# A hybrid decoder step on eight cores: fused two-operation LayerNorms, evictions ahead of moments, transfers placed anew, the last tile ended in halves

## The chip, the cores and the metric

The kernel runs on one Trainium2 chip, the same program on all eight cores, each with its own eighth of the data. The metric is the device time in microseconds (us) of the slowest core. Each core has a TensorE (PE) for matmuls, a VectorE (DVE), a ScalarE (ACT), a GpSimd (POOL), a SyncE queue (SP) that issues most transfers, and 16 DMA engines that carry them out.

## The reference: what is computed

One decoder layer for 8 prompts of 2048 tokens (one prompt to a core) and 128 single-token samples (16 to a core), width 1024. The first half of the layer (an SSM mixer and a gated MLP mixer, merged by sigmoid gates into `merged`) is not touched by the change, except where it overlaps the first LayerNorm. What matters here is the rest:

```python
mix = merged @ w_out + b_out
x1 = layer_norm(DN_ALPHA * x + mix, ln1_g, ln1_b)
ff = jnp.square(jax.nn.relu(x1 @ w_up + b_up)) @ w_down + b_down
ple = jax.nn.sigmoid(x1 @ w_ple_gate + b_ple_gate) * (p @ w_ple)
x2 = layer_norm(DN_ALPHA * x1 + ff + ple, ln2_g, ln2_b)
```

`layer_norm` is (x - mean) * rsqrt(var + eps) * g + b over the 1024 columns. `w_up` is 1024x4096, `w_down` 4096x1024.

## The kernel before

Tokens lie on partitions in tiles of 128 rows by 1024 columns (`strm`, f32). The blocks part takes four blocks of tokens one after the other: blocks 0 to 2 have four tiles (512 tokens), block 3 has four and a fifth of the 16 samples (528 tokens; `strms`). The order of every engine's instructions is written by hand; semaphores (`wait_ge` on a mark such as `at("dve", "wev", bi, c, h)`) are the only links.

For each block TensorE runs: the transposes of x1 (`turn`), the up projection in 8 groups of 4 slices (`mi` 0 to 31) with matmuls of 512 columns (264 twice in block 3), then `w_out` of the next block, then the down projection in 8 groups `(h, kg)`: h is the half of the output columns, kg a quarter of the 4096 hidden rows. Between the tiles of a down group it runs the gate pieces `(h, c)` (`branch`), placed by `down_order`: `{c: piece}` puts the piece behind tile c of that group. In block 3 the tiles of a group go in the order 4, 0, 1, 2, 3 (`LAST`). A piece needs the bias sum (`pgb`) of the piece before it in block 3, and the product (`pl`) of the one two before. Block 3 runs the groups of h=0 only; its half h=1 comes at the end, tile by tile over all 32 slices, from `wlast`, 4 MB of `w_down` held in SBUF (the 16 samples are done for both halves in the groups of h=0, so the first of these needs `wlast` too). The tile c of h=1 waits until VectorE has evicted the same bank (`downps` 3, 0, c).

VectorE does for each block: the squares of the relu (`hid`), one per slice, and between them, one step per slice, the second LayerNorm of the block before (`ln2`: `down_out`, the moments, `ln2_norm`) and `pre` (alpha*x + b_out on the freshly loaded x); then `ln1_stats` (evict both halves of w_out, then moments), then `ln1` and `residual` around the pieces of the down projection. GpSimd turns variances into 1/sqrt (`rstd`: `lrs[..., 1:2]`). A LayerNorm is three instructions over 1024 columns: subtract and multiply with two per-row scalars (`ts`, line 600), times g (`tt`, line 595), plus b (`tt`, line 595). After block 3 comes a tail: VectorE evicts and normalises the five tiles, SP stores them.

SP's queue is in order. For every block it passes 16 slots `cg`; a slot loads one group of weights into the ring (`load_group`: four transfers of 256 KB into 9 slots; it waits until TensorE has finished the group `cg` of this block), and around it are stores of the block before (`store`, which wait for `ln2`), loads of x for the block after (`load_x`, which wait for the store's completion), and in block 3 the `wlast` transfers.

Line numbers that the text uses: 595 `tt`, 600 `ts`, 604 `stt`, 620 `stats`, 624 `aggr`, 546 and 548 `rstd` on GpSimd, 414 ring transfers, 432 `store`, 448 `wlast`, 1472 every matmul, 1804 the transposes.

## Time and profile before

| | us |
|---|---|
| median of 3 timed runs | 1043.86 (1042.13 to 1044.78) |
| profiled execution, slowest core (4), its span | 1048.6 |
| profiled execution, the other cores | 1034.3 to 1046.9 |
| TensorE busy on core 4 | 942.0 (90%) |
| VectorE busy on core 4 | 703.2 (67%) |

The profile is of one execution, its time is the span of its slowest core; nothing of that execution is known around the span. It is 0.45% above the median of the timed runs. The times in the views are microseconds from the start of the span of the core named. A number in brackets at the end of a row is idle time of that engine just before, with what ended it.

### The profile page before, as it was taken

The page shows a single profiled execution, that of the slowest core. Times are in us where ns is not written, and L with a number is a line of the kernel's source. Part 1 is how long each engine was busy: PE and PEld are TensorE (multiplying, and loading weights), DVE is VectorE, ACT ScalarE, POOL GpSimd, SP SyncE. Part 2 cuts the span into 40 slices and gives each one's busy share as a digit, 9 for nine tenths or more (in the row PEclk, how much of TensorE's full clock was granted, in tenths as well). Part 3 has the DMA queues.
Part 4 walks back from the last instruction along what each step waited for, and adds up shares of the span by engine and source line. Part 5 has one row for each costly group of instructions (what it writes and reads, how often), then busy time and mean ns, then how long its engine had stood idle before and what let it go on. Part 6 is the DMA issues. An engine that isn't in the chain of part 4 may idle for free.

```text
span 1048.6 us, 17840 instructions; the slowest of 8 cores (1034.3 to 1048.6 us)
## 1 busy us (share of the span) xinstructions
PE 942.0 (90%) x5661; PEld 483.2 (46%) x5746; DVE 703.2 (67%) x1149; ACT 310.2 (30%) x461; POOL 104.6 (10%) x174
## 2 busy tenths in 40 slices
PE   2589867689989999799999999999998999988995
PEld 0345435355455445644444444444443445754442
DVE  6888778893465656645774596854776874855476
ACT  4345564454432212333100242001331002542100
POOL 2006440000000020000100110100100100100000
PEclk9899988898999999999999999999999999999998
DMA  9999998403727885277354468233493334694101
GB/s 130 167 130 122 103 121 114 70 22 63 114 57 144 158 101 61 75 217 231 101 161 121 121 194 258 74 120 99 131 277 118 104 97 102 177 311 146 31 3 80
DMA packets 98511, 131.72 MB, mean 126 GB/s; under 512 B 6899, under 2 KB 88691, under 8 KB 97846
## 3 DMA queue, kind: packets, MB, share of 16 engines
q1 hardware_dynamic: 80790, 93.81, 30.1%
q0 software_dynamic: 17632, 36.78, 27.8%
q8 instruction: 49, 0.80, 0.3%
q14 instruction: 40, 0.33, 0.1%
HBM read 156.48 MB, written 27.64 MB: 176 GB/s over the span
## 4 chain that ended last, share of the span: by engine, by line
PE 68%; DVE 13%; DMA 8%; issue 6%; ACT 2%; POOL 1%; DVEq 0%; SPq 0%; POOLq 0%; ACTq 0%
PE psa L1472 47%; PE psb L1472 20%; DMA ring<-sc_w_up 3%; DMA Wu<-w_in 2%; DMA xJ<-xT 2%; DVE k L595 2%; DVE strm L595 2%; DVE lst L620 1%; ACT CAp L1246 1%; PE psa L1804 1%; DVE strm L604 1%; DVE pgt L595 1%; DMA o_y<-strm 1%; DMA strm<-x_tok 1%; DVE psa L604 1%
## 5 line engine op out<-in xcount | busy, mean ns | idle before, releaser
L1472 PE MATMUL psa<-x1T,ring 128*128 128x512 bf16 (+1 forms) x1264 | 228.4, 338 | 7.6 <-DMA ring<-sc_w_up 5.6
L1472 PE MATMUL psb<-ring,hid 128*128 128x512 bf16 x876 | 199.6, 379 | 1.5 <-issue 0.3
L1472 PEld LDWEIGHTS psa<-x1T,ring 128*128 128x128 bf16 x1280 | 121.0, 98 | 114.6 <-issue 15.2
L595 DVE TENSOR_TENSOR hid<-rl 128x512 bf16<-128x512 f32 (+1 forms) x160 | 93.9, 587 | 78.6 <-ACT rl L1249 76.4
L1249 ACT ACTIVATE rl<-psa,cst 128x512 f32<-128x512 f32 (+1 forms) x160 | 96.7, 605 | 143.2 <-PE psa L1472 137.6
L1472 PEld LDWEIGHTS psb<-ring,hid 128*128 128x128 bf16 x896 | 86.5, 98 | 104.1 <-issue 2.8
L1249 ACT ACTIVATE pgt<-pgt 128x512 f32<-128x512 f32 (+1 forms) x34 | 21.4, 629 | 274.6 <-DVE pgt L595 274.6
L1249 ACT ACTIVATE sig<-psa,bhalf 128x512 f32<-128x512 f32 (+1 forms) x100 | 60.2, 605 | 135.7 <-PE psa L1472 120.3
L1472 PE MATMUL psa<-xJ,Wgb 128*128 128x512 bf16 (+1 forms) x312 | 63.0, 343 | 3.8 <-DVE T L604 3.4
L1472 PE MATMUL psa<-xJ,Wub 128*128 128x512 bf16 (+1 forms) x158 | 36.0, 391 | 32.0 <-DMA xJ<-xT 30.1
L1472 PE MATMUL psa<-xJ,Wga 128*128 128x512 bf16 (+1 forms) x315 | 61.5, 337 | 2.5 <-DVE yT L604 2.3
L1472 PE MATMUL psa<-Wpg,x1T 128*128 128x512 bf16 (+1 forms) x265 | 63.2, 384 | 0.4
L604 DVE SCALAR_TENSOR_TENSOR mgt<-sig,psa 128x512 f32<-128x512 f32 (+1 forms) x60 | 35.1, 584 | 42.1 <-PE psa L1472 35.1
L595 DVE TENSOR_TENSOR pgt<-psa,bpg 128x512 f32<-128x512 f32 (+1 forms) x34 | 23.5, 690 | 52.7 <-PE psa L1472 52.3
L546 POOL TENSOR_SCALAR lrs<-lmv 128x1 f32<-128x1 f32 (+1 forms) x34 | 13.0, 381 | 411.2 <-DVE lmv L624 411.2
L1472 PE MATMUL psa<-Wout,merged 128*128 128x512 bf16 (+1 forms) x204 | 45.3, 388 | 5.0 <-DVE strm L604 4.6
L620 DVE BATCH_NORM_STATS2 lst<-strm 128x6 f32<-128x512 f32 x64 | 44.4, 693 | 5.7 <-DVE strm L604 0.5
L1472 PEld LDWEIGHTS psa<-xJ,Wgb 128*128 128x128 bf16 x320 | 30.9, 99 | 28.1 <-issue 6.2
L1472 PEld LDWEIGHTS psa<-xJ,Wga 128*128 128x128 bf16 x320 | 31.2, 98 | 26.8 <-issue 2.3
L1472 PEld LDWEIGHTS psa<-Wpg,x1T 128*128 128x128 bf16 (+1 forms) x272 | 26.0, 98 | 31.9 <-issue 2.1
L595 DVE TENSOR_TENSOR strm<-strm,bg 128x1024 f32<-128x1024 f32 x32 | 39.1, 1223 | 2.1
L1472 PEld LDWEIGHTS psa<-xJ,Wub 128*128 128x128 bf16 x160 | 17.2, 111 | 48.9 <-issue 40.0
(203 smaller groups left out, 1202.2 us busy)
## 6 DMA issues: line engine op xcount, KB each, us to landing
ring<-sc_w_up SPq DMA_DIRECT2D x128, 256.0 KB, 5.5
ring<-sc_w_down SPq DMA_DIRECT2D x112, 256.0 KB, 4.1
sc_w_up<-w_up POOLq DMA_DIRECT2D x8, 1024.0 KB, 24.5
sc_w_down<-w_down POOLq DMA_DIRECT2D x16, 512.0 KB, 13.2
strm<-x_tok SPq DMA_DIRECT2D x16, 512.0 KB, 8.1
o_y<-strm SPq DMA_DIRECT2D x16, 512.0 KB, 6.6
wlast<-sc_w_down SPq DMA_DIRECT2D x4, 1024.0 KB, 11.5
xJ<-xT POOLq DMA_DIRECT2D x3, 1024.0 KB, 22.4
```

Source lines behind the costliest of these rows:

```text
L546: pool(g.tensor_scalar(out=lrs[0:p, s_, c, 0:1], in0=lmv[0:p, s_, c, 1:2], scalar1=EPS, scalar2=None, op0=ALU.add).then_inc(pool_done, 1))
L595: did(v.tensor_tensor(out=out, in0=a, in1=b, op=op).then_inc(dve_done, 1))
L604: did(v.scalar_tensor_tensor(out=out, in0=a, scalar=s, in1=b, op0=op0, op1=op1).then_inc(dve_done, 1))
L620: did(v.bn_stats(out=out, in_=a).then_inc(dve_done, 1))
L1246: act(s.activation(out=out, in_=a, func=AF.Copy).then_inc(act_done, 1))
L1249: act(s.activation(out=out, in_=a, func=f, **kw).then_inc(act_done, 1))
L1472: return t.matmul(out, lhsT=lhsT, rhs=rhs, start=start, stop=stop, **kw)
L1804: j = t.transpose(PSH[k % 2][:, c * 128:c * 128 + p], x1b_half(bi, c, k // 4)[0:p, (k % 4) * 128:(k % 4) * 128 + 128], identb[0:p, 0:p])
```

## The change

Six edits, none in what is computed:

1. Both LayerNorms use two instructions of `scalar_tensor_tensor`: (x - mean) * g, then (..) * rstd + b. The first waits only for the mean; the wait on GpSimd's rstd stands ahead of the second. As x now lacks the factor rstd when `residual` reads it, GpSimd computes alpha*rstd (`ln1a`) and `residual` uses it.
2. `ln1_stats` of blocks 1 to 3 is taken apart: each half of a tile is evicted (`wout_ev`), and after each eviction one half of a tile's moments, or a `pre`, is done. `pre` of the next block stands at slices 22, 26 and 30 for tiles 0 to 2; tile 3 follows the first eviction, tile 4 the fourth.
3. SP stores and loads of x come one slot earlier (slots 2 to 5 and 3 to 6).
4. `wlast` comes in 16 transfers of 256 KB between the ring transfers of slots 4, 5, 7 and 8 of block 3, with a semaphore for each quarter, not in four of 1 MB at slots 1 to 4 with one semaphore for all.
5. `down_order` of block 3: the two pieces of the sample tile, which stood in one group, are apart, and the last piece, (1, 3), moves from group (0, 2) into group (0, 3), behind tile 0.
6. The last tile: its second half on TensorE is done as two quarters of 256 columns (`downq`), the moments of that tile in four pieces, the last LayerNorm instruction and the store in two halves.

```diff
-    return [((0, 0), {0: (0, 4), 2: (1, 4), 3: (0, 0)}), ((0, 1), {0: (0, 1), 1: (0, 2), 2: (0, 3), 3: (1, 0)}),
-            ((0, 2), {0: (1, 1), 1: (1, 2), 2: (1, 3)}), ((0, 3), {})]
+    return [((0, 0), {0: (0, 4), 2: (0, 0)}), ((0, 1), {0: (0, 1), 1: (0, 2), 2: (0, 3), 3: (1, 0)}),
+            ((0, 2), {0: (1, 4), 2: (1, 1), 3: (1, 2)}), ((0, 3), {0: (1, 3)})]
...
+                    if last is not None:
+                        kk = 8 * last + 2 * i
+                        sp.dma_start(out=wlast[:, kk:kk + 2, :], in_=wsc["w_down"][128 * kk:128 * kk + 256, 512:1024].rearrange("(a p) n -> p a n", p=128)).then_inc(ld_last[last], 16)
...
-                    if bi and 3 <= cg <= 6:
-                        store(bi - 1, cg - 3)
-                    if bi and 4 <= cg <= 7 and bi < 3:
-                        sp.wait_ge(out_y[cg - 4], 16 * bi)
-                        load_x(bi + 1, cg - 4)
-                        if bi == 2 and cg == 6:
+                    if bi and 2 <= cg <= 5:
+                        store(bi - 1, cg - 2)
+                    if bi and 3 <= cg <= 6 and bi < 3:
+                        sp.wait_ge(out_y[cg - 3], 16 * bi)
+                        load_x(bi + 1, cg - 3)
+                        if bi == 2 and cg == 5:
                             load_x(3, 4)
                     if gi < len(GROUPS):
-                        load_group()
-
-                    if bi == 3 and 1 <= cg <= 4:
-                        if cg == 1:
-                            sp.wait_ge(pe_done, at("pe", "xt", 3, 7))
-                        sp.dma_start(out=wlast[:, 8 * cg - 8:8 * cg, :], in_=wsc["w_down"][1024 * cg - 1024:1024 * cg, 512:1024].rearrange("(a p) n -> p a n", p=128)).then_inc(ld_last, 16)
+                        load_group({4: 0, 5: 1, 7: 2, 8: 3}.get(cg) if bi == 3 else None)
...
-            for c in LAST:
+            for c in LAST[:4]:
                 store(3, c)
-            for c in range(4):
+            for h in range(2):
+                hs = slice(h * 512, h * 512 + 512)
+                sp.wait_ge(dve_done, at("dve", "ln2h", h))
...
+                if which == "ln1":
+
+                    g.wait_ge(pool_done, pool.n)
+                    pool(g.tensor_scalar(out=lrs[0:p, 0, c, 0:1], in0=lrs[0:p, 0, c, 1:2], scalar1=ALPHA, scalar2=None, op0=ALU.mult).then_inc(pool_done, 1))
+                    pool.mark("ln1a", bi, c)
...
+            def wout_ev(bi, c, h):
+
                 p = TILES[bi][c]
                 x = tile_strm(bi, c)
-                for h in range(2):
-                    hs = slice(h * 512, h * 512 + 512)
-                    v.wait_ge(pe_done, at("pe", "wout", bi, c, h))
-                    for q in range(0, 128 if c == 4 else 32, 32):
-                        stt(x[0:p, hs], PS[(2 if bi else 4) + h][q:q + p, :], 0.25, x[0:p, hs], ALU.mult, ALU.add)
-                    dve.mark("wev", bi, c, h)
...
+            def ln1_half(bi, c, h):
+
+                p = TILES[bi][c]
+                stats(lst[0:p, 0, c, h * 6:h * 6 + 6], tile_strm(bi, c)[0:p, h * 512:h * 512 + 512])
+                if h:
+                    aggr(lmv[0:p, 0, c, :], lst[0:p, 0, c, :].rearrange("p (h s) -> p h s", h=2))
+                    dve.mark("ln1aggr", bi, c)
+
...
-                stt(x, x, ALPHA, bdn[0:p, :], ALU.mult, ALU.add)
+                v.wait_ge(pool_done, at("pool", "ln1a", bi, c))
+                stt(x, x, lrs[0:p, 0, c, 0:1], bdn[0:p, :], ALU.mult, ALU.add)
...
-                    v.wait_ge(pool_done, at("pool", "ln1", bi, c))
-                    ts(x, x, lmv[0:p, 0, c, 0:1], lrs[0:p, 0, c, 1:2], ALU.subtract, ALU.mult)
-                    yield
                     if bi == 0 and c == 0:
                         v.wait_ge(ld_ln1, 32)
-                    tt(x, x, g1[0:p, :], ALU.mult)
+                    stt(x, x, lmv[0:p, 0, c, 0:1], g1[0:p, :], ALU.subtract, ALU.mult)
                     yield
                     if c == 0:
                         v.wait_ge(pe_done, at("pe", "wout", bi, len(TILES[bi]) - 1, 1))
+                    v.wait_ge(pool_done, at("pool", "ln1", bi, c))
                     for h in range(2):
                         hs = slice(h * 512, h * 512 + 512)
-                        tt(x1b_half(bi, c, h)[0:p], x[:, hs], b1[0:p, hs], ALU.add)
+                        stt(x1b_half(bi, c, h)[0:p], x[:, hs], lrs[0:p, 0, c, 1:2], b1[0:p, hs], ALU.mult, ALU.add)
...
-                v.wait_ge(pool_done, at("pool", "ln2", bi, c))
-                ts(x, x, lmv[0:p, 1, c, 0:1], lrs[0:p, 1, c, 1:2], ALU.subtract, ALU.mult)
-                yield
                 if (bi, c) == (0, 0):
                     v.wait_ge(ld_ln2, 32)
-                tt(x, x, g2[0:p, :], ALU.mult)
-                yield
-                tt(x, x, b2[0:p, :], ALU.add)
+                stt(x, x, lmv[0:p, 1, c, 0:1], g2[0:p, :], ALU.subtract, ALU.mult)
+                yield
+                v.wait_ge(pool_done, at("pool", "ln2", bi, c))
+                if (bi, c) == (3, 3):
+
+                    for h in range(2):
+                        hs = slice(h * 512, h * 512 + 512)
+                        stt(x[:, hs], x[:, hs], lrs[0:p, 1, c, 1:2], b2[0:p, hs], ALU.mult, ALU.add, lag=h)
+                        dve.mark("ln2h", h)
+                else:
+                    stt(x, x, lrs[0:p, 1, c, 1:2], b2[0:p, :], ALU.mult, ALU.add)
...
-                    if mi in (23, 26, 28, 30, 31) and done < todo:
+                    if mi in (22, 26, 30) and done < todo:
...
-                    ln1_stats(bi + 1, c)
+                    for h in range(2):
+                        wout_ev(bi + 1, c, h)
+                        if (c, h) == (0, 0):
+                            pre(bi + 1, 3)
+                        elif (c, h) == (1, 1) and todo == 5:
+                            pre(bi + 1, 4)
+                        else:
+                            next(moments1)
...
-                before = {(0, 0): 10, (0, 1): 3, (0, 2): 3}
+                before = {(0, 0): 7, (0, 1): 2, (0, 2): 2}
...
+            x = tile_strm(3, 3)
+            for q in range(2):
+                qs_ = slice(512 + 256 * q, 768 + 256 * q)
+                v.wait_ge(pe_done, at("pe", "downq", q))
+                tt(x[:, qs_], PS[q][:, 0:256], x[:, qs_], ALU.add)
+                stats(sgs[:, 12 + 6 * q:18 + 6 * q], x[:, qs_])
+            aggr(lmv[:, 1, 3, :], sgs[:, 0:24].rearrange("p (h s) -> p h s", h=4))
+            dve.mark("ln2aggr", 3, 3)
+            for _ in ln2_norm(3, 3):
+                pass
 
...
-                        if c == 4 and kg == 0:
-                            t.wait_ge(ld_last, 64)
+                        if c == 4:
+                            t.wait_ge(ld_last[kg], 64)
...
-                    for c in range(4):
+                    for c in range(3):
                         bank = PS[4 + c]
                         t.wait_ge(dve_done, at("dve", "downps", bi, 0, c))
                         for k in range(32):
                             j = mm(bank, hid[:, k, c * 128:c * 128 + 128], wlast[:, k, :], k == 0, k == 31)
                         done(j, "down", bi, 1, c)
+                    t.wait_ge(dve_done, at("dve", "pl", 3, 1, 3))
+                    for q in range(2):
+                        for k in range(32):
+                            j = mm(PS[q][:, 0:256], hid[:, k, 384:512], wlast[:, k, 256 * q:256 * q + 256], k == 0, k == 31)
+                        done(j, "downq", q)
     return nc
```

## Rows read from the trace of the kernel before

**Rows 1.** The page: its head and part 1.

```profile
span 1048.6 us, 17840 instructions; the slowest of 8 cores (1034.3 to 1048.6 us)
...
PE 942.0 (90%) x5661; PEld 483.2 (46%) x5746; DVE 703.2 (67%) x1149; ACT 310.2 (30%) x461; POOL 104.6 (10%) x174
```

**Rows 2.** TensorE's waits from 430 us on, core 4: total, times, longest.

```profile
PE psa L1472 <- DMA ring<-sc_w_up: 5.6, 10, 1.5
PE psa L1472 <- DVE strm L604: 4.6, 6, 2.4
```

**Rows 3.** The same view of core 0.

```profile
PE psa L1472 <- DVE strm L604: 3.9, 6, 1.8
PE psa L1472 <- DMA ring<-sc_w_up: 3.4, 5, 2.1
```

**Rows 4.** Timeline, start of block 0, core 4: start, duration, engine, instruction.

```profile
439.04 0.44 PE L1804 MATMUL psa<-identb,merged 128*128 128x128 bf16 x5 [1.02 <-DVE merged L595]
```

**Rows 5.** Timeline, w_out of block 3, core 4.

```profile
794.12 1.23 DVE L604 SCALAR_TENSOR_TENSOR strm<-strm,bo 128x1024 f32<-128x1024 f32 x1 [1.95 <-DMA strm<-x_tok]
...
798.01 4.16 PE L1472 MATMUL psa<-Wout,merged 128*128 128x512 bf16 x12 [2.37 <-DVE strm L604]
```

**Rows 6.** Stretches of core 4: length, busy time by engine, PEclk, DMA share, GB/s.

```profile
888.00:956.00 68.00, 63.54 (x534) 46.82 (x534) 44.07 (x89) 30.75 (x64) 4.53 (x8) 1.00 0.75 219
800.00:805.00 5.00, 4.78 (x18) 1.99 (x17) 2.55 (x5) 0.00 (x0) 0.79 (x2) 0.74 0.01 2
920.00:925.00 5.00, 4.83 (x42) 3.77 (x43) 3.96 (x7) 2.40 (x5) 0.00 (x0) 1.00 1.04 311
```

**Rows 7.** Timeline, the pieces of the sample tile in block 3, core 4.

```profile
964.28 2.27 DVE L595 TENSOR_TENSOR pgt<-psa,pgt 16x512 f32<-16x512 f32 x3
966.69 1.01 PE L1472 MATMUL psa<-Wple,pTb 128*128 128x512 bf16 x2 [2.55 <-DVE pgt L595]
967.50 3.06 PE L1472 MATMUL psa<-Wpg,x1T 128*128 128x512 bf16 x8
```

**Rows 8.** Timeline, VectorE and TensorE around the last groups, core 4.

```profile
1000.09 0.69 DVE L595 TENSOR_TENSOR pgt<-psa,bpg 128x512 f32<-128x512 f32 x1 [0.81 <-PE psa L1472]
1003.26 1.47 DVE L595 TENSOR_TENSOR strms<-psa,strms 16x512 f32<-16x512 f32 x2
1008.28 0.69 DVE L595 TENSOR_TENSOR strm<-psb,strm 128x512 f32<-128x512 f32 x1
1009.46 27.79 PE L1472 MATMUL psb<-wlast,hid 128*128 128x512 bf16 x126
```

**Rows 9.** Timeline, VectorE in the last tile, core 4.

```profile
1038.34 0.69 DVE L595 TENSOR_TENSOR strm<-psb,strm 128x512 f32<-128x512 f32 x1
1039.13 0.69 DVE L620 BATCH_NORM_STATS2 lst<-strm 128x6 f32<-128x512 f32 x1
...
1041.47 0.81 DVE L600 TENSOR_SCALAR strm<-strm,lmv,lrs 128x1024 f32<-128x1024 f32 x1 [1.33 <-POOL lrs L548]
...
1043.72 1.23 DVE L595 TENSOR_TENSOR strm<-strm,bb 128x1024 f32<-128x1024 f32 x1
```

**Rows 10.** Groups by shape from 430 us, core 4: busy, mean ns of one, idle before.

```profile
L600 DVE TENSOR_SCALAR strm<-strm,lmv,lrs 128x1024 f32<-128x1024 f32 x29 | 23.5, 810 | 6.8 <-POOL lrs L548 5.3
L595 DVE TENSOR_TENSOR strm<-strm,bg 128x1024 f32<-128x1024 f32 x29 | 35.5, 1223 | 1.8
L604 DVE SCALAR_TENSOR_TENSOR strm<-strm,bdn 128x1024 f32<-128x1024 f32 x16 | 19.5, 1221 | 0.7
```

**Rows 11.** Timeline after two waits: w_out on core 5, up projection on core 0.

```profile
796.87 8.75 PE L1472 MATMUL psa<-Wout,merged 128*128 128x512 bf16 x32 [3.95 <-DVE strm L604]
...
928.50 9.68 PE L1472 MATMUL psa<-x1T,ring 128*128 128x264 bf16 x66 [2.11 <-DMA ring<-sc_w_up]
```

**Rows 12.** The page, part 6: a transfer by its line, KB, us to landing.

```profile
o_y<-strms SPq DMA_DIRECT2D x1, 64.0 KB, 1.9
```

**Rows 13.** The view of all cores: span and mean granted clock of core 0.

```profile
core 0: 1046.9 us, clock 0.966
```

More of the change, by code:

```diff
@@ L343, in build @@
         ld_p = sem("ld_p")
-        ld_last = sem("ld_last")
+        ld_last = [sem(f"ld_last{i}") for i in range(4)]
         cast_up, cast_down, cast_pg = sem("cast_up"), sem("cast_down"), sem("cast_pg")
@@ L400, in _, with load_group @@
             gi = 0
-            def load_group():
+            def load_group(last=None):
                 nonlocal gi
+                if last == 0:
+                    sp.wait_ge(pe_done, at("pe", "xt", 3, 7))
                 for i, (nm, k, c0) in enumerate(GROUPS[gi]):
@@ L1190, in _ @@
                     pass
+                moments1 = ln1_moments(bi + 1) if bi < 3 else iter(())
                 for c in range(todo):
-                    ln1_stats(bi + 1, c)
+                    for h in range(2):
+                        wout_ev(bi + 1, c, h)
[5 more added lines that the diff above has]
+                            next(moments1)
+                for _ in moments1:
+                    pass
                 norm = ln1(bi + 1) if bi < 3 else iter(())
                 join()
-                before = {(0, 0): 10, (0, 1): 3, (0, 2): 3}
+                before = {(0, 0): 7, (0, 1): 2, (0, 2): 2}
                 n = 0
@@ L1233, in _ @@
                 down_out(3, 0, c)
-                ln2_stats(3, c, 0)
+                if c < 3:
+                    ln2_stats(3, c, 0)
+                else:
+                    for q in range(2):
+                        stats(sgs[:, 6 * q:6 * q + 6], tile_strm(3, 3)[:, 256 * q:256 * q + 256], lag=q)
             for _ in ln2_norm(3, 4):
                 pass
-            for c in range(4):
+            for c in range(3):
                 down_out(3, 1, c)
@@ L1918, in _ @@
                 if bi == 3:
-                    for c in range(4):
+                    for c in range(3):
                         bank = PS[4 + c]
```

22 lines of the change are left out of this document (17 added, 5 removed).

## The prediction, made before the changed kernel ran

> **What bounds the kernel now.** I read the page first, then the cores, TensorE's waits, and the timeline wherever one of them fell. The page says that TensorE is busy for 942.0 of 1048.6 us and VectorE for 703.2 [rows 1]: TensorE is the bound, and an edit pays if it takes away time in which TensorE stands still, or work behind its last matmul. From the blocks part on (430 us) core 4 waits 4.6 us for evictions on line 604 and 5.6 us for ring transfers [rows 2]; core 0 waits 3.9 and 3.4 us [rows 3]. The timeline gives their places.
>
> Before block 0 the transposes wait 1.02 us for the last x1 tile [rows 4]. In w_out ahead of block 3 the `pre` of tile 3 waits for its x until 794.12; behind it stand a second `pre` and the evictions, and TensorE resumes only at 798.01, after 2.37 us [rows 5]. The rest of the 4.6 us are five waits of 0.26 to 0.70 us, where an eviction stood behind a tile's moments. The up projection of block 3 takes 68 us with 63.54 of work, and in its middle the 16 DMA engines are full (share 1.04, 311 GB/s) [rows 6]. In block 3 the two pieces of the sample tile stand close together: each costs VectorE an extra 2.27 us for three additions, and TensorE waits 2.55 us [rows 7]. Last, behind the last matmul, VectorE and the store take the whole tail [rows 8, 9].
>
> The clock has a part. After the wait at 798 the granted clock is 0.74 in a stretch of 5 us [rows 6], a mixture of 2.4 and 1.2 GHz. The next tile's matmuls show it: 12 take some 4.4 us start to start, where 12 at the tail's rate (128 in 27.79 us, 0.217 each [rows 8]; two records are missing) take 2.6: 1.8 us lost. After 2.55 us of waiting, ten matmuls take 3.9 us and not 2.2 [rows 7]: 1.6 lost.
>
> **The change part by part, on core 4.**
>
> *Evictions first, loads a slot earlier.* TensorE makes half a tile in 8 x 0.217 = 1.73 us. VectorE now does between two halves an eviction (0.69) and half the moments (0.69 [rows 9]; with the aggregate every second time 0.3 more), with 0.1 between instructions 1.6 to 1.9, while TensorE writes the other bank. So no wait should stay. x of tile 3 is asked for one slot (6.9 us) earlier, and its `pre` stands behind the first eviction. Gain 4.6, and the lost clock 1.8.
>
> *Fused LayerNorm, in block 0.* A `ts` takes 0.81, a `tt` 1.22, a `stt` over the same 1024 columns 1.22 [rows 10]; 3.25 us become 2.44. With two steps per tile instead of three the twelve slots of the gate loop hold all of `ln1(0)`, and the 1.02 us go. In the other blocks the norms lie under the up matmuls. A tile of ln2 now takes four slices and not five; the work per slice stays nearly equal (0.69 + 0.69 + 0.2 + 2.44 with gaps 4.4 us over 4 slices, against 5.3 over 5), under 1.73 us a slice together with `hid`. This counts nothing; without that cover it would cost up to 0.3 us a slice for half the slices. GpSimd's extra instruction is ready long before `residual`.
>
> *Pieces apart.* (0, 4) and (1, 4) now have full groups between them, so both the 2.55 and the 1.6 go: 4.2.
>
> *Transfers.* A group of ring loads is 1 MB, a store 0.5 MB, a quarter of `wlast` 1 MB. Before, slots 1 to 4 of block 3 carried 2, 2, 2.5, 2.5 MB; a group lasts 7.4 us, in which 311 GB/s move 2.3 MB. Now slots 2 and 3 carry 1.5, slots 4 and 5 2.5, slot 6 1, slots 7 and 8 2. Two slots are still over what fits, without a full one ahead of them, but the small `wlast` pieces now stand between the ring pieces. The bounds are nothing gained and all 68 - 63.54 = 4.5; I take half, 2.2, as half of the overload is left. The Trainium skill (DMA: Bandwidth & Descriptors, Rules for kernel authors) advises transfers of 1 MB and over, and by that rule the spreading into 16 small ones gives nothing back, which is the second rival below. The trace agrees that a larger transfer moves more in its time: the stores of the tail, further down, are the rows for it.
>
> Upstream on core 4: 4.6 + 1.8 + 1.0 + 4.2 + 2.2 = 13.8.
>
> *The last piece, moved: a new wait.* VectorE runs in order, and its evictions of h=0 stand behind all pieces. Before, the bias sum of the last piece starts at 1000.09; then come its product, the sample tile's evictions and moments (1003.26 to 1008.2), and bank 4 is free at 1008.28 + 0.69 = 8.9 us after the bias sum, just before TensorE wants it at 1009.46 [rows 8]. That was 40 large matmuls and a sample tile (9.4 us) ahead. Now piece (1, 3) stands behind tile 0 of the last group: only three tiles, 24 x 0.217 = 5.2 us, lie between it and the point where TensorE wants bank 4. With 0.4 us to the start of the bias sum, the bank is free 0.4 + 8.9 - 5.2 = 4.1 us too late. Nothing else is queued for TensorE, so it stands 4.1 us. Core 5, after 3.95 us of waiting, took 8.75 us for 32 matmuls [rows 11], against 6.9: the clock costs up to 1.8, and I take 1.6. The cover of before was 0.5 us; the move overdraws it.
>
> *The last tile.* Two quarters of 256 columns: 64 matmuls at half the length, +0.3. Before, VectorE ends 1043.72 + 1.23 = 1044.95 [rows 9], 7.7 us behind TensorE (1009.46 + 27.79 = 1037.25 [rows 8]); 1.1 of it is backlog, as each tile costs 6.7 of VectorE's time. Now a tile costs 0.8 + 0.8 + 0.3 + 1.33 + 1.33 = 4.6, so no backlog, and GpSimd's 1.33 us [rows 9] lie under the first fused instruction. Behind the last matmul: 0.1 + a quarter's eviction 0.55 + its moments 0.55 + aggregate 0.35 + 1.4 + 0.8 + 0.7 = 4.4. Gain 3.3. The store took 1048.6 - 1044.95 = 3.65 for 512 KB, and 64 KB took 1.9 [rows 12]; 256 KB lie at 2.65 between them, 2.8 with the first half in flight. Gain 0.8.
>
> Tail: 4.1 + 1.6 + 0.3 - 3.3 - 0.8 = +1.9. The two ends nearly cancel.
>
> Of fusing, the Trainium skill (VectorE: DVE Perf Modes, Rules for kernel authors) says not to fuse chained operations for speed but to make them fewer. Taken as no gain per instruction fused, the last tile would be 0.8 worse than above; the row of `stt` says that two operations cost as much as one.
>
> **The sum.** Core 4: 1048.6 - 13.8 + 1.9 = 1036.7. The metric is the slowest core, so core 0 (1046.9 [rows 13]) is done too: evictions 3.9 [rows 3]; 1.0; piece 2.6; ring 3.4 with the clock lost after it (66 matmuls in 9.68 us where 7.7 would do [rows 11]: 2.0), half of 5.4 is 2.7; together 10.2, and 1046.9 - 10.2 + 1.9 = 1038.6. Core 0 is then the slowest: 1048.6 - 1038.6 = 10.0. On the median of the runs, which lies 4.7 below the profiled span: 1043.86 - 10.0 = **1033.9**.
>
> **The rivals.**
>
> 1. *The new wait isn't there or is covered* (the pieces' chain on VectorE is shorter than read). For it: before, the same chain was just in time. Against: the order is fixed and every term is a row. Without 4.1 and 1.6: 1028.2.
> 2. *The transfers stay the bound in block 3.* For it: slots 4 and 5 are as full as before, and ring pieces now queue behind `wlast` pieces. Nothing gained on core 0 (+2.7), and up to 3 more where two groups wait 1.5 us longer each: 1036.6 to 1040. A time above 1040.7 would need this and the clock at 1.2 GHz for several microseconds longer at the tail.
> 3. *Slower: SP stands at the earlier stores.* A store in slot 2 waits for ln2 of tile 0, and all ring loads are behind it. It decides when tile 0 ends later than group 1 does. Group 1 ends with slice 7 (counted from 0), ln2 of tile 0 takes six steps now and ends in slice 5, so with slices of 8 x 0.217 = 1.73 us some 2 to 3 us are spare. If VectorE were 4 us later than that in three blocks, each first store would hold TensorE about 4 us: 12 to 14 us back, 1046 to 1048. Against: VectorE's steps per slice fit.
>
> **How the numbers follow.** The chance of the forecast is 0.50, of the covered wait 0.17, of the transfers 0.26 (of which 0.07 end within 0.3%), of SP's stand 0.05, of other sums near no change 0.02. 0.3%, 3.1 us, is about what a measurement of this kernel tells from no change. The range goes from 1027.5 (first rival with a little more of the ring) to 1040 (second rival's top); it leaves out SP's stand and the ends. Faster 0.86, same 0.09, slower 0.05.
>
> **What would show it.** TensorE's waits on line 604 in w_out gone; no wait at the sample pieces; the ring waits of block 3 about half; one new wait of about 4 us before the first `wlast` matmul of tile 0, on an eviction, with a granted clock under 1 behind it; about 7.2 us from the last matmul to the end. Wrong if the new wait is absent (faster), or if ring waits grow or TensorE waits on the ring in blocks 1 and 2 (slower).

## The result, and the profile after

| | us |
|---|---|
| before, median of 20 runs | 1044.15 |
| after, median of 20 runs | 1041.44 |
| ratio after / before, runs of one chip set side by side | 0.9959 (0.9942 to 0.9975) |
| forecast | 1033.9 (1027.5 to 1040.0) |
| profiled execution of after: its time, its slowest span (core 4) | 1042.44, 1040.9 |

In some executions cores of one die ran at a lower granted clock and took longer: they are in the two medians, but not in the ratios, here and below (a dash in a table stands where they leave nothing to read), and without them the medians are 1043.8 and 1039.6 us.

By the ratio the change makes the kernel faster by 0.41%, 4.3 us. The direction was forecast, the size was not: 10 us were expected. The median of all 20 runs lies 1.4 us above the range; the 1039.6 us lie 0.4 us inside its upper end, which changes nothing about a gain of less than half the forecast.

The head of the page of after, and its part 1, beside [rows 1]:

```profile
span 1040.9 us, 17913 instructions; the slowest of 8 cores (1029.4 to 1040.9 us)
...
PE 941.6 (90%) x5693; PEld 486.5 (47%) x5778; DVE 683.7 (66%) x1119; ACT 310.2 (30%) x461; POOL 115.2 (11%) x191
```

VectorE has 19.5 us less to do, TensorE as much as before, GpSimd 10.6 more. The span is TensorE's work plus its waits. These are its waits on core 4 from 410 us on, in the view of [rows 2] (total, times, longest), with the loop ahead of block 0 now inside the stretch:

```profile
PE psb L1527 <- DVE strm L606: 4.0, 1, 4.0
PE psa L1527 <- DMA ring<-sc_w_up: 3.7, 4, 1.3
PE psa L1527 <- DVE mgt L615: 1.8, 5, 0.5
PE psa L1859 <- DVE merged L615: 1.6, 1, 1.6
PE psa L1527 <- DVE strm L615: 0.9, 1, 0.9
```

Of the 4.6 us for evictions in w_out 0.9 are left (last row); the ring's 5.6 are 3.7. The first row is new and stands in one piece. The third and fourth lie ahead of block 0 and are not in the sum of the prediction; before, they were 0.7 (two waits) and 1.98 us (see the gate loop below).

**Stages.** One execution's span says little about single microseconds: the part ahead of block 0, which the edits hardly touch, takes 425 to 442 us from core to core and run to run, and the metric is the slowest of eight such cores. So I cut every trace at the same events and took means over the eight cores. "gate" is from the last w_out matmul of the front to the first transpose of block 0, T the transposes and what follows up to the first up matmul, U an up projection, W a w_out, D3 the down groups of block 3 with the new wait, L the `wlast` matmuls up to the last, tail what follows it. "Sum" is all from the first transpose on; D0 to D2 (225.5 in each trace, 0.1 more after) aren't shown.

```
                  gate    T    U0    W1    U1    W2    U2    W3    U3    D3     L   tail    sum
before            45.8  6.92  57.2 14.28  55.0 15.42  55.0 19.61 64.18 54.89 27.79 11.30  607.1
before, again     45.8  6.93  58.1 14.28  55.1 15.46  55.2 18.04 63.23 55.31 27.79 11.31  606.2
after             46.9  5.81  57.3 14.10  55.2 13.81  55.3 16.17 63.59 55.85 29.64  7.85  600.1
after, again      46.9  5.80  57.1 14.10  55.6 13.81  55.7 16.18 64.33 55.89 29.61  7.85  601.4
```

Gate and sum together go from 652.5 (mean of two) to 647.7: 4.8 us less, which is the timed 4.3 within the draws. The places: W1 to W3 -4.5; T -1.1 and gate +1.1, so nothing; D3 +0.8; L +1.8; U3 +0.3; the other U and D1 +0.3; tail -3.5.

**w_out.** TensorE in w_out ahead of block 3, after, core 4. Where [rows 5] had 2.37 there is no wait any more; the longest left is at the sample tile, at the end:

```profile
806.89 0.61 PE L1527 MATMUL psa<-Wout,merged 128*16 128x512 bf16 x8 [0.94 <-DVE strm L615]
```

**The gate loop** ahead of block 0, TensorE of core 4, first before, then after. The kernel before waits ahead of the first transpose too (1.98), and once more between the transposes: that is the 1.02 of [rows 4], and it is gone. The loop's own matmuls wait on VectorE's product (`mgt`) twice before, 0.34 each, and five times after, 1.8 in all; one and two are shown:

```profile
422.26 0.61 PE L1472 MATMUL psa<-vb,Wpb 128*128 128x264 bf16 x4 [0.34 <-DVE mgt L604]
...
437.56 0.47 PE L1804 MATMUL psa<-identb,merged 128*128 128x128 bf16 x3 [1.98 <-DVE merged L604]
```

```profile
418.46 0.61 PE L1527 MATMUL psa<-vb,Wpb 128*128 128x264 bf16 x4 [0.52 <-DVE mgt L615]
...
424.81 0.61 PE L1527 MATMUL psa<-vb,Wpb 128*128 128x264 bf16 x4 [0.48 <-DVE mgt L615]
...
440.18 0.82 PE L1859 MATMUL psa<-identb,merged 128*128 128x128 bf16 x8 [1.64 <-DVE merged L615]
```

**Ring and `wlast` in block 3**, TensorE and two stretches of after, core 4 (length, busy time of PE, PEld, DVE, ACT, POOL, then PEclk, DMA share, GB/s). They answer to [rows 6]: 64.00 with 60.77 of work, so 3.2 us are not work, against 4.5, and the DMA engines are still full in the middle (1.03):

```profile
931.03 7.39 PE L1527 MATMUL psa<-x1T,ring 128*128 128x264 bf16 x62 [0.96 <-DMA ring<-sc_w_up]
...
940.25 7.07 PE L1527 MATMUL psa<-x1T,ring 128*128 128x264 bf16 x58 [1.06 <-DMA ring<-sc_w_up]
```

```profile
884.00:948.00 64.00, 60.77 (x523) 46.10 (x521) 41.41 (x83) 30.74 (x64) 3.71 (x8) 1.00 0.67 202
930.00:935.00 5.00, 4.04 (x36) 3.11 (x36) 1.78 (x5) 1.92 (x4) 0.00 (x0) 1.00 1.03 343
```

**The new wait**, VectorE and TensorE of after, core 4, and the two stretches from 1000 us on. It is the order of [rows 8], read against a bank that is wanted earlier: bias sum of the last piece, sample tile, then the eviction that frees the bank. The granted clock is 0.59 and 0.73 in these 10 us, so part of them ran at 1.2 GHz:

```profile
993.80 0.69 DVE L606 TENSOR_TENSOR pgt<-psa,bpg 128x512 f32<-128x512 f32 x1 [1.89 <-PE psa L1527]
...
996.97 1.46 DVE L606 TENSOR_TENSOR strms<-psa,strms 16x512 f32<-16x512 f32 x2
...
1001.99 0.69 DVE L606 TENSOR_TENSOR strm<-psb,strm 128x512 f32<-128x512 f32 x1
...
1002.83 23.29 PE L1527 MATMUL psb<-wlast,hid 128*128 128x512 bf16 x94 [4.03 <-DVE strm L606]
```

```profile
1000.00:1005.00 5.00, 2.17 (x6) 0.81 (x7) 4.28 (x8) 0.00 (x0) 0.77 (x2) 0.59 0.01 3
1005.00:1010.00 5.00, 5.00 (x19) 1.95 (x18) 4.36 (x8) 0.00 (x0) 0.00 (x0) 0.73 0.00 2
```

**The last tile**, VectorE and GpSimd of after, core 4, beside [rows 9]. Two fused instructions (1.28 and 1.42) stand where three were, but GpSimd's first instruction on one column, which is handed its input at 1034.6, takes 1.25 us and ends with VectorE's first fused one, and VectorE waits 0.97 for the second:

```profile
1034.33 0.26 DVE L635 BATCH_NORM_AGGREGATE lmv<-sgs 128x2 f32<-128x24 f32 x1
1034.70 1.28 DVE L615 SCALAR_TENSOR_TENSOR strm<-strm,lmv,bg 128x1024 f32<-128x1024 f32 x1
...
1036.95 1.42 DVE L615 SCALAR_TENSOR_TENSOR strm<-strm,lrs,bb 128x512 f32<-128x512 f32 x2 [0.97 <-POOL lrs L554]
```

```profile
1034.82 1.25 POOL L552 TENSOR_SCALAR lrs<-lmv 128x1 f32<-128x1 f32 x1 [4.54 <-DVE lmv L635]
1036.21 0.57 POOL L554 TENSOR_TENSOR lrs<-lrs,mhalf 128x1 f32<-128x1 f32 x1
```

### The profile page after: what moved, and what is told of

Its sections match the earlier page's. It is cut to its first block, busy times and chain, and to the rows that moved or that the text cites. A ratio compares the mean times of both kernels' runs of the same rounds, so it can differ in the third digit from the quotient of the medians.

```text
span 1040.9 us, 17913 instructions; the slowest of 8 cores (1029.4 to 1040.9 us)
## 1 busy us (share of the span) xinstructions
PE 941.6 (90%) x5693; PEld 486.5 (47%) x5778; DVE 683.7 (66%) x1119; ACT 310.2 (30%) x461; POOL 115.2 (11%) x191
## 4 chain that ended last, share of the span: by engine, by line
PE 75%; DVE 8%; DMA 7%; issue 5%; ACT 2%; SPq 1%; POOL 1%; DVEq 0%; POOLq 0%; ACTq 0%
PE psa L1527 50%; PE psb L1527 24%; DMA Wu<-w_in 2%; DMA xJ<-xT 2%; DMA ring<-sc_w_up 2%; DVE k L606 1%; DVE strm L615 1%; SPq L376 1%; PE psa L1859 1%; ACT CAp L1301 1%; DVE merged L615 1%; DMA yT<-yS 1%; DVE psa L615 1%; DVE vb L606 1%; DVE yT L615 1%
## 5 line engine op out<-in xcount | busy, mean ns | idle before, releaser
L1527 PE MATMUL psa<-xJ,Wgb 128*128 128x512 bf16 (+1 forms) x312 | 64.2, 347 | 3.9 <-DVE T L615 3.4
L615 DVE SCALAR_TENSOR_TENSOR mgt<-sig,psa 128x512 f32<-128x512 f32 (+1 forms) x60 | 35.1, 585 | 45.8 <-PE psa L1527 35.9
L552 POOL TENSOR_SCALAR lrs<-lmv 128x1 f32<-128x1 f32 (+1 forms) x34 | 17.9, 528 | 395.7 <-DVE lmv L635 395.7
L615 DVE SCALAR_TENSOR_TENSOR strm<-strm,lmv,bg 128x1024 f32<-128x1024 f32 x32 | 41.0, 1282 | 2.2
L1527 PE MATMUL psa<-vb,Wpb 128*128 128x512 bf16 (+1 forms) x159 | 35.2, 345 | 5.5 <-DVE mgB L615 3.7
```

The lines of the kernel that those rows point to most:

```text
L552: pool(g.tensor_scalar(out=lrs[0:p, s_, c, 0:1], in0=lmv[0:p, s_, c, 1:2], scalar1=EPS, scalar2=None, op0=ALU.add).then_inc(pool_done, 1))
L615: did(v.scalar_tensor_tensor(out=out, in0=a, scalar=s, in1=b, op0=op0, op1=op1).then_inc(dve_done, 1))
L1527: return t.matmul(out, lhsT=lhsT, rhs=rhs, start=start, stop=stop, **kw)
```

## The experiments

Each kernel is compared with the kernel before on the same chip; the ratios have 95% intervals. The stage figures in the text are means over cores, as above, and this table holds those that a verdict rests on ("sum" without the gate):

```
                  gate    T    W3    U3    D3     L   tail    sum   ratio to before
piece order alone 45.8  6.81 18.48 63.74 55.79 30.02 10.40  608.6   1.0019 (0.9991 to 1.0047)
eviction first    46.9  5.71 16.18 63.22 51.65 27.87 10.07  595.5   0.9914 (0.9883 to 0.9946)
stores late       46.9  5.78 16.27 63.98 55.85 29.83  7.88  600.5   0.9955 (0.9924 to 0.9986)
wlast in 1 MB     46.9  5.72 16.18 64.98 55.80 30.01  8.20  603.6   0.9974 (0.9951 to 0.9998)
wlast even        46.9  5.76 16.18 60.76 55.83 29.88  7.84  596.6   0.9924 (0.9894 to 0.9954)
two steps a slot  49.1  5.37 16.18    -  55.89    -   7.89    -     0.9967 (0.9945 to 0.9990)
steps spread      46.4  5.78 16.18 62.63 55.85 29.85  7.85  598.9   0.9961 (0.9938 to 0.9983)
g from PSUM       46.9  5.83 16.18 63.10 55.89 29.49  7.02  599.2   -
first + PSUM      46.9  5.73 16.18 62.29 51.68 27.87  7.00  590.9   0.9881 (0.9854 to 0.9908)
all together      46.4  5.73 16.17 60.73 51.63 27.87  7.00  591.5   0.9844 (0.9802 to 0.9886)
```

### Both kernels once more

No edit. The question is how much of the missing gain is the draw of the profiled executions.

> The kernel before, unchanged, profiled a second time. Theory A (the first profile was a slow draw): mean over the cores of the time from the first transpose of block 0 to the end is 603 to 605 us instead of 607.1, because the waits in w_out ahead of block 3 (19.6 us for the stage) and in block 3's up projection (64.2 us) were above their usual size; the up projection comes out at 62 to 63.5. Theory B (the first profile was typical): 606.5 to 607.5, and what the timed runs lack against the profiles lies ahead of block 0, in which the cores differ by 5 us and more.

Measured: ratio 0.9975 (0.9936 to 1.0015) for the same kernel. The spans of its cores, in the view of all cores, run from 1032.6 to 1044.9:

```profile
core 0: 1032.6 us, clock 0.975
...
core 3: 1044.9 us, clock 0.974
```

Their mean is 1037.5, against 1043.0 in the execution that the prediction was made from. Core 0, second slowest there with 1046.9 [rows 13], is the fastest here. W3 is 1.6 us shorter and U3 1.0 (stage table), so two of the stages from which I took gains had been drawn long. The whole from the first transpose on is only 0.9 shorter (606.2; neither of the two expected ranges holds it), as U0 is 0.9 longer; the other 4.5 us between the two means lie ahead of block 0.

> The changed kernel, unchanged, profiled a second time. If its stages are as steady as they looked (all but the three up projections of blocks 0, 2 and 3 equal to 0.1 us), the mean from the first transpose to the end is 599 to 601 us; the wait ahead of wlast is 4.03 us on every core.

Measured: 1042.63, ratio 0.9947 (0.9917 to 0.9977). W1, W2, W3, D3, L and tail come back within 0.04 us; the U stages move by up to 0.7, and the sum (601.4) just misses the 599 to 601 expected. The gains in w_out and in the tail, and the price of the new wait, are thus properties of the kernel; those on the ring are not seen at all.

### The piece order alone, in the kernel before

```diff
-    return [((0, 0), {0: (0, 4), 2: (1, 4), 3: (0, 0)}), ...
-            ((0, 2), {0: (1, 1), 1: (1, 2), 2: (1, 3)}), ((0, 3), {})]
+    return [((0, 0), {0: (0, 4), 2: (0, 0)}), ...
+            ((0, 2), {0: (1, 4), 2: (1, 1), 3: (1, 2)}), ((0, 3), {0: (1, 3)})]
```

> The kernel before with one edit alone, the order of block 3's pieces (sample pieces apart, last piece behind tile 0 of the last group). By my steps: the wait of 2.55 us and its clock go (3.1 in the mean), a wait of 4.0 and 1.8 us of clock come, so the two stages after the up projection come to 82.7 plus 2.7 = 85.4 to 85.8 us; the tail loses the 1.1 us of backlog that the wait hides, 11.3 to 10.2. The edit alone costs 1.5 to 2 us. Rival (it gains, the wait of 4 us exists only together with the other edits): 79.6 us for the two stages and a tail of 11.3.

Measured: 1.0019, and a sum of 608.6 against 606.65. The wait is there, on core 4 as everywhere (waits from 950 us on):

```profile
PE psb L1472 <- DVE strm L595: 4.0, 1, 4.0
```

D3 rises 0.7 and L 2.2 although the wait between the sample pieces is gone, and the tail gets back 0.9, as VectorE catches up during the wait: edit 5 by itself costs about 2 us in the profile. The timed ratio points the same way but its interval holds 1.

### The first `wlast` eviction ahead of the sample tile

```diff
+            down_out(3, 0, 0)
             down_out(3, 0, 4)
             ln2_stats(3, 4, 0)
             down_out(3, 1, 4)
             ln2_moments(3, 4)
             for c in range(4):
-                down_out(3, 0, c)
+                if c:
+                    down_out(3, 0, c)
```

> The changed kernel, with VectorE's eviction of tile 0 of h=0 put ahead of the sample tile's evictions and moments. Theory A (the moved last piece made the wait of 4.03 us ahead of the last 27.8 us of matmuls, and the clock lost behind it is its consequence): the wait goes to 0, the last stage goes from 29.6 to 28.1 us, and the time falls by 5 to 6 us against the changed kernel, a ratio to before of 0.990 to 0.991. Rival (the wait only shows where VectorE is late anyway, and comes back at the next bank or as backlog in the tail): the time falls by under 2 us and a wait on an eviction of tile 1 or 2 appears.

Measured: 1037.25, ratio 0.9914 (0.9883 to 0.9946), some 4 to 5 us under after, where 5 to 6 were expected. TensorE on core 4 goes into the `wlast` matmuls with no wait in front:

```profile
993.43 20.88 PE L1529 MATMUL psb<-wlast,hid 128*128 128x512 bf16 x96
1014.15 7.15 PE L1529 MATMUL psa<-wlast,hid 128*128 128x256 bf16 x64
```

96 matmuls take 20.88 us, 0.217 each; in after 94 records took 23.29. D3 falls by 4.2 and L by 1.8, so the wait and the clock behind it were 6.0 us, the forecast's 4.1 + 1.6 within 0.3. But the tail grows from 7.85 to 10.07. VectorE, core 4:

```profile
1021.24 1.28 DVE L615 SCALAR_TENSOR_TENSOR strm<-strm,lrs,bb 128x1024 f32<-128x1024 f32 x1 [0.97 <-POOL lrs L554]
...
1023.69 0.42 DVE L606 TENSOR_TENSOR strm<-psa,strm 128x256 f32<-128x256 f32 x1
...
1027.37 1.42 DVE L615 SCALAR_TENSOR_TENSOR strm<-strm,lrs,bb 128x512 f32<-128x512 f32 x2 [0.97 <-POOL lrs L554]
```

TensorE's last matmul ends at 1021.3, and VectorE takes the second quarter, with no idle time in front of it, at 1023.69: it is 2.4 us behind, with 0.97 us of waiting for GpSimd in each tile. The new wait had been hiding that backlog.

### Stores and loads back in their old slots

```diff
-                    if bi and 2 <= cg <= 5:
-                        store(bi - 1, cg - 2)
-                    if bi and 3 <= cg <= 6 and bi < 3:
+                    if bi and 3 <= cg <= 6:
+                        store(bi - 1, cg - 3)
+                    if bi and 4 <= cg <= 7 and bi < 3:
```

> The changed kernel with stores and loads of x back in slots 3 to 6 and 4 to 7. Theory A (w_out ahead of block 3 was freed by the order on VectorE, not by earlier loads): that stage stays at 16.2 us, against 18.0 to 19.6 before. Theory B (the loads of x decide): it goes back to 17 us and above on several cores. For block 3's up projection: slots 4 and 5 stay at 2.5 MB and slot 6 goes to 1.5, so I expect 63 to 65 us.

Measured: 0.9955 (0.9924 to 0.9986), as after. W3 is 16.27 and not 16.17, and the wait in it (core 0, 780 to 815 us) is the same:

```profile
PE psa L1527 <- DVE strm L615: 0.9, 1, 0.9
```

So the 2.65 us won in W3 come from VectorE's new order and shorter norms (edits 1 and 2, which no run parts), and the earlier loads are worth 0.1. I had credited both together.

### `wlast`: large pieces as before, and an even spread

The first puts four transfers of 1 MB at slots 1 to 4, as the kernel before has them, with a semaphore each; the second puts two of 256 KB into each of the eight slots 2 to 9.

```diff
-                        load_group({4: 0, 5: 1, 7: 2, 8: 3}.get(cg) if bi == 3 else None)
+                        load_group()
+
+                    if bi == 3 and 1 <= cg <= 4:
...
+                        sp.dma_start(out=wlast[:, 8 * cg - 8:8 * cg, :], ...).then_inc(ld_last[cg - 1], 16)
```

> The changed kernel, with wlast as before again: four transfers of 1 MB behind slots 1 to 4 of block 3 (a semaphore for each stays). Theory A (placing and cutting the wlast transfers gained nothing, as slots 4 and 5 are as full as slots 3 and 4 were): the up projection of block 3 stays at 63.1 to 64.2 us in the mean over the cores. Theory B (they helped, and something else, such as VectorE with its norms in fewer slices, took it back): it is 1 to 2 us longer than the changed kernel's, 64.5 to 65.5.

```diff
-                    if last is not None:
-                        kk = 8 * last + 2 * i
+                    if last is not None and i % 2:
+                        kk = 4 * last + i - 1
...
-                        load_group({4: 0, 5: 1, 7: 2, 8: 3}.get(cg) if bi == 3 else None)
+                        load_group(cg - 2 if bi == 3 and 2 <= cg <= 9 else None)
```

> The changed kernel, with the 16 wlast transfers two to a slot in slots 2 to 9 of block 3, so that no slot carries over 2 MB. Theory A (TensorE waits there for bytes, 2.3 MB fit in a group): ring waits in block 3 fall to near 0, its up projection to 61 us in the mean over the cores, 2.3 us less. Rival (the waits come from how transfers interleave or from the other cores' traffic to the same memory): 63 us and more, as before.

Measured: 0.9974 (0.9951 to 0.9998) with the large pieces, 0.9924 (0.9894 to 0.9954) with the even spread. U3 is 64.98 and 60.76. Waits on core 4 from 870 to 955 us with the large pieces, then TensorE and a stretch with the even spread:

```profile
PE psa L1529 <- DMA ring<-sc_w_up: 3.9, 6, 1.7
```

```profile
906.25 30.50 PE L1527 MATMUL psa<-x1T,ring 128*128 128x264 bf16 x256 [0.22 <-ACT rl L1304]
...
910.00:915.00 5.00, 4.88 (x43) 3.74 (x42) 2.38 (x7) 2.56 (x6) 0.00 (x0) 1.00 0.85 306
```

256 matmuls in a row with no wait for the ring, and in the middle of them the DMA engines are at 0.85, not full, while moving 306 GB/s. Every trace with the change's placing has a U3 of 62.3 to 64.3 (seven of them), both traces with the even one 60.8 and 60.7 (on single cores 60.7 to 61.3), before had 63.2 and 64.2. The change's placing and the even one have the same pieces of 256 KB, so it is the placing that counts: with two slots over what fits, as before, U3 stays where it was. With the large pieces, beside stores that now come a slot earlier, three slots (2 to 4) carry 2.5 MB, so their 64.98 says nothing about the size of a piece alone, though it lies in the range expected for edit 4 having helped. Single differences under 1 us between the others are not settled by one trace each; a gain of edit 4 over large pieces of 1.0 us (64.98 against the 63.96 of after's two) is one of them.

### The norm's steps in the gate loop

```diff
-                    else:
+                    elif u == 2:
                         next(norm0, None)
+                        next(norm0, None)
```

> The changed kernel, with the eight steps of block 0's first LayerNorm taken two at a time in the four slots with units of 512 columns, none in the eight slots of 264. Theory A (a fused instruction of 1.28 or twice 0.75 us overfills VectorE's 2.7 us in a slot of 264 columns): TensorE's waits on mgt before block 0, five on core 4 with 1.8 us in total, go, the stage from there is 1.5 to 2 us shorter. Rival (VectorE is over its time with two steps in a slot of 512 columns as well): new waits of the same size in the first four slots, nothing gained.

```diff
-                    else:
+                    elif u == 2 or m % 2 == 0:
                         next(norm0, None)
```

> The changed kernel, with block 0's eight LayerNorm steps one to a slot in the four slots of 512 columns, and in every other one of the eight slots of 264. Theory A (one fused step in each slot of 264 overfills VectorE, as two steps in a slot of 512 did): TensorE's waits on mgt go, the gate stage from the last w_out matmul of block 0 to the first transpose goes from 46.9 us to 45.2 or less, below the 45.8 of before. Rival (the slots of 512 are the ones that overfill): the stage stays at 46.9 or above.

The LayerNorm of block 0 has eight steps, two for each of its four tiles. The change takes them in the first eight of the twelve slots (four of 512 columns, then four of the eight of 264). The first kernel here puts two into each of the four slots of 512; the second puts one into each of these and into every second slot of 264. Measured: 0.9967 with a gate of 49.1, where 1.5 to 2 us less than 46.9 were expected, and 0.9961 with a gate of 46.4, where 45.2 or less was expected. TensorE on core 4, first and second kernel:

```profile
410.82 0.61 PE L1528 MATMUL psa<-vb,Wpb 128*128 128x264 bf16 x4 [2.40 <-DVE mgt L615]
```

```profile
414.01 0.61 PE L1527 MATMUL psa<-vb,Wpb 128*128 128x264 bf16 x4 [0.21 <-DVE mgt L615]
...
426.40 0.95 PE L1859 MATMUL psa<-identb,merged 128*128 128x128 bf16 x8 [2.30 <-DVE merged L615]
```

Two steps in a slot are the worst (2.40 at once). Steps spread over the slots shorten the waits inside (0.9 for 1.8) and lengthen the one at the end (2.30 against 1.64), as the last step now stands in the last slot but one: 0.5 us won, and 45.8, the value of before, was not reached. Not that VectorE is full over the whole loop: in after it idles in each of the last three slots, 0.92 and 0.38 us at a time. It is full where every slot holds a step.

### The first fused instruction with g in PSUM

ScalarE copies g of ln2 into two free banks late in block 3, and the full tiles of block 3 read it from there, so VectorE's instruction has only one large operand in SBUF.

```diff
-                stt(x, x, lmv[0:p, 1, c, 0:1], g2[0:p, :], ALU.subtract, ALU.mult)
+                if bi == 3 and c < 4:
+                    v.wait_ge(act_done, at("act", "gps"))
+                    stt(x, x, lmv[0:p, 1, c, 0:1], psa[0:p, 1024:2048], ALU.subtract, ALU.mult)
```

> The changed kernel, with ln2's factor g for the four tiles of the tail read from two PSUM banks that ScalarE fills, so that VectorE's first fused instruction reads one operand from SBUF and one from PSUM. Theory A (GpSimd is held while VectorE runs an instruction with two SBUF operands): GpSimd's first small instruction takes 0.22 us instead of 1.25, VectorE's wait of 0.97 on it falls to 0.1 or less, and the tail from the last matmul to the end goes from 7.8 to 6.9 us. Rival (GpSimd's first instruction is slow for another reason, such as the size of its neighbours' traffic): it stays at 1.25 and the tail at 7.8.

There is no ratio; the profiled execution took 1039.28 us. VectorE and GpSimd, core 4:

```profile
1023.25 1.28 DVE L615 SCALAR_TENSOR_TENSOR strm<-strm,lmv,psa 128x1024 f32<-128x1024 f32 x1
1024.64 1.41 DVE L615 SCALAR_TENSOR_TENSOR strm<-strm,lrs,bb 128x512 f32<-128x512 f32 x2
```

```profile
1023.37 0.22 POOL L552 TENSOR_SCALAR lrs<-lmv 128x1 f32<-128x1 f32 x1 [5.57 <-DVE lmv L635]
```

The same GpSimd instruction, again beside a 1.28 us instruction of VectorE, takes 0.22 and not 1.25, and VectorE doesn't wait. The tail is 7.02 on average, 0.83 less (6.9 was expected). The next kernel has this edit and the first eviction ahead, to see if the backlog goes with it.

> The changed kernel with both tail edits: tile 0 of h=0 evicted first, g of the tail read from PSUM. With the eviction first alone the wait of 4.03 us and its lost clock went (6.0 us) but the tail grew from 7.8 to 10.1, which I read as VectorE's backlog that the wait had hidden: a tile costs VectorE 5.6 us there with the 0.97 spent on GpSimd, and the chain starts late. Theory A (backlog): at 4.6 us a tile the backlog is gone before the last tile, the tail is 7.0 us, and the sum of the last two stages is 3 us below that of the eviction alone. Rival (another wait holds the last tile, such as the first half's quarters): the tail stays above 9.

Measured: 1031.88, ratio 0.9881 (0.9854 to 0.9908); tail 7.00, sum 590.9. VectorE, core 4, waits for TensorE at the second quarter and for GpSimd nowhere:

```profile
1017.68 0.42 DVE L606 TENSOR_TENSOR strm<-psa,strm 128x256 f32<-128x256 f32 x1 [0.50 <-PE psa L1538]
...
1019.10 1.28 DVE L615 SCALAR_TENSOR_TENSOR strm<-strm,lmv,psa 128x1024 f32<-128x1024 f32 x1
```

### The four edits that helped, together

Eviction first, g in PSUM, `wlast` even, steps spread.

> The changed kernel with all four edits that gained in the experiments: tile 0 of h=0 evicted first, g of the tail read from PSUM, wlast two transfers to a slot in slots 2 to 9, block 0's LayerNorm steps spread over every second slot of 264 columns. If the gains add (6.8 us for the two tail edits, 2.5 for wlast, 0.55 for the gate stage), the time from the first transpose to the end is 591 us in the mean over the cores against 600.1 of the changed kernel, and the ratio to before 0.984 to 0.987. If a gain of one only moves time into the wait of another, it is 594 us and above.

Measured: 1030.32, ratio 0.9844 (0.9802 to 0.9886): 1.56% faster than before, some 12 us faster than after. Every stage is where the single edits put it (gate 46.4, U3 60.73, D3 51.63, L 27.87, tail 7.00). The sum, 591.5, is not under the 590.9 of the kernel without the even spread, as its one trace drew 58.2 for U0 against 56.6. On core 4, from 430 us on, TensorE waits for the ring nowhere (its longest three waits are shown), and in block 3 no core does:

```profile
PE psa L1870 <- DVE merged L615: 2.3, 1, 2.3
PE psa L1870 <- ACT x1T L1307: 1.6, 3, 0.6
PE psa L1538 <- DVE strm L615: 0.9, 1, 0.9
```

Not tried: the last tile's rstd on VectorE itself, and the steps of `ln1(0)` moved out of the gate loop.

## Why the prediction was wrong in its size

The forecast had the order of things right and was 5.7 us too high (10.0 against 4.3). Its own sum for core 0 was 10.2 - 1.9 = 8.3; the other 1.7 came from subtracting core 0's forecast from core 4's span. Against the 4.8 of the stage table, by steps:

| step, on core 0 | forecast | measured (mean of cores) | difference |
|---|---|---|---|
| evictions first, loads earlier | 3.9 | 4.5 | +0.6 |
| last x1 tile of block 0, with the gate loop | 1.0 | 0.0 | -1.0 |
| sample pieces apart | 2.6 | 3.3 | +0.7 |
| transfers, U3 | 2.7 | -0.3 | -3.0 |
| other U, D1 | 0 | -0.3 | -0.3 |
| new wait, clock, quarters | -6.0 | -5.9 | +0.1 |
| last tile and store | 4.1 | 3.5 | -0.6 |
| all | 8.3 | 4.8 | -3.5 |

"Sample pieces" is what D3 leaves once the 4.03 of the new wait are taken off. The rest up to 10.0 is the base.

- **Transfers: failed.** "I take half, 2.2, as half of the overload is left" was interpolation between bounds 4.5 apart, and the end that held was nothing gained, the second rival. A ring that is asked for 2.5 MB in a slot that moves 2.3 waits as it did. The even spread shows that more was to be had: 3 us against before came with two pieces in each of eight slots. The rule I cited (the Trainium skill, DMA: Bandwidth & Descriptors, Rules for kernel authors), transfers of 1 MB and over, speaks for large pieces; here pieces of 256 KB spread evenly beat pieces of 1 MB by 4.2 us in U3, and the measurement decides. The two placings differ in slots too, so this does not say that small pieces are better by themselves, nor that the rule is wrong for equal slots.
- **Fused LayerNorm in block 0: failed.** "The twelve slots of the gate loop hold all of `ln1(0)`" counted steps, not time. TensorE takes 2.7 us for a slot of 264 columns, and VectorE has three products of 0.43 there. The four such slots that follow the large ones now all hold a step of 1.28 or of 1.62 (two halves) besides, some 3.0 and 3.4 us in all; before, steps of 0.81, 1.23 and 1.49 took turns. So VectorE is late with the gate's own product (`mgt`), and TensorE waits five times, 1.8 us, where two waits made 0.7; the last four slots hold no step, and VectorE idles in three of them. The wait ahead of the first transpose is 1.64 instead of 1.98. T fell by the forecast 1.0 (1.1), and the gate rose by the same; 0.8 of that are these waits, the other 0.3 was not traced.
- **The base: failed.** The gain was read off one execution, and its slowest core was then compared with another core. (Its cores averaged 1043.0 where the same kernel gave 1037.5 the next time, but most of that lies ahead of block 0 and was in no term.) Where all cores gain alike, the slowest of eight gains what the mean gains, not the distance between two cores' draws. W3 (19.6 and 18.0) had been drawn long as well: the lost clock of 1.8 that I took on core 4 exists in some draws only.
- **New wait: right.** 4.1 forecast, 4.03 measured, on the named bank and eviction; with its clock and the quarters 6.0 against 5.9, and 6.0 when it was taken away. The quarters are the small part: without the wait L is 27.87 against 27.79 before, 0.1 where I had 0.3. The first rival (covered) is out. That the move of the last piece costs more than parting the sample pieces gives (3.3) is what the piece order alone showed.
- **Evictions: right in size, half right in cause.** Most of the waits of 0.26 to 0.70 went, and W3 fell to between 16.1 and 16.3 on every core; "no wait should stay" missed one of 0.94. The earlier slot for x gave 0.1 at most.
- **Last tile: right but for one cover.** "GpSimd's 1.33 us lie under the first fused instruction" was the failed step: they can't run under it. GpSimd's read is held until VectorE's instruction ends, so 0.97 us stand in the open, and VectorE needs 5.3 us behind the last matmul where I had 4.4. The store took 2.5 (forecast 2.8). The trace of before held the warning, in block 1's up projection on core 4: there the same GpSimd instruction took 0.67 beside a product of VectorE (`hid`) of 0.69, and 0.22 in the last tile of before, where VectorE stood waiting:

```profile
601.55 0.69 DVE L595 TENSOR_TENSOR hid<-rl 128x512 bf16<-128x512 f32 x1
601.65 0.67 POOL L546 TENSOR_SCALAR lrs<-lmv 128x1 f32<-128x1 f32 x1 [2.06 <-DVE lmv L624]
...
1040.36 0.22 POOL L546 TENSOR_SCALAR lrs<-lmv 128x1 f32<-128x1 f32 x1 [5.78 <-DVE lmv L624]
```

- **Fusing itself.** The rule weighed in the prediction (the Trainium skill, VectorE: DVE Perf Modes, Rules for kernel authors) would have made the last tile 0.8 worse than forecast, and the tail did come out 0.65 worse. But not by that rule: the two fused instructions took 1.28 + 1.42 where three took 0.81 + 1.22 + 1.23 [rows 9, 10], and with g in PSUM the tail is 7.0, under the 7.2 forecast.
- **SP at the earlier stores** (third rival): not seen; U1 and U2 are 55.0 to 55.8 in all traces, and old slots gave the same ratio.

## What to carry to other kernels

A steady loop is not free cover because its slots can be counted: put the moved instruction's time beside the slot's slack, and see which slots it really falls into, for the engine that fills it and for the one that waits on it. Moving work past a bank's eviction must be priced by what TensorE still has ahead of it, and a wait that you then remove may uncover the next engine's backlog. Take gains from stages averaged over all cores and, if there are two, over two executions; a difference between two cores of one execution is a draw.

## What the runs showed of the hardware

**GpSimd and VectorE on SBUF.** A GpSimd instruction on 128x1 took 1.25 us while VectorE ran `scalar_tensor_tensor` with two 128x1024 operands in SBUF, and 0.22 when one of the two lay in PSUM. The duration of VectorE's instruction didn't change (1.28). The Trainium skill (SBUF — State Buffer, Who interferes with whom) says that a VectorE instruction with two SBUF inputs contends with a GpSimd instruction that reads SBUF, and that the one that started first keeps the ports to its end; these traces agree.

**Fused instructions with a column operand.** By shape from 430 us on, after, core 4 (busy, mean ns of one, idle before): a `scalar_tensor_tensor` whose scalar is a column in SBUF is some 60 ns longer than one with a constant, at 1024 and at 512 columns:

```profile
L615 DVE SCALAR_TENSOR_TENSOR strm<-strm,lmv,bg 128x1024 f32<-128x1024 f32 x28 | 35.9, 1282 | 1.7
...
L615 DVE SCALAR_TENSOR_TENSOR strm<-pgt,strm 128x512 f32<-128x512 f32 x32 | 22.2, 692 | 3.4
...
L615 DVE SCALAR_TENSOR_TENSOR merged<-strm,lrs,bb 128x512 bf16<-128x512 f32 x25 | 18.7, 749 | 2.0
...
L615 DVE SCALAR_TENSOR_TENSOR strm<-strm,bo 128x1024 f32<-128x1024 f32 x12 | 14.7, 1221 | 0.7 <-DVE strm L615 0.5
```

**DMA.** Nearly the same rate was seen with the engines full (311 GB/s at a share of 1.04 [rows 6]) and not full (306 GB/s at 0.85, with the even spread), so the rate of a stretch alone doesn't tell whether there is room left. What makes up the difference was not studied.

**Eight cores are eight draws.** In 14 executions of after the cores' means lie between 1032.0 and 1034.3 with a standard deviation of 3.6 to 4.6 each, and the slowest of the eight averages 1038.4: some 5 us of the metric are the maximum over cores. The scatter is made ahead of block 0 and behind it: in the two traces of after the time to the first transpose has a standard deviation over the cores of 4.3 and 2.3 us, the rest one of 2.1 and 3.7, most of it in the U stages. Its cause was not studied.
